# Two transformer blocks in one kernel: the values product of the differential attention inside the attention's own steps

## Chip, cores, metric

One core of a Trainium2 chip runs the whole program: TensorE (PE) for matmuls, VectorE (DVE), ScalarE (ACT), GpSimd (POOL), and SyncE (SP), which issues most DMAs. The metric is the time of one execution on the device in microseconds (us), lower is better.

## The reference, cut

Two blocks on 512 tokens of width 1024, in float32. What matters here is the second attention of the first block:

```python
proj = jnp.einsum('bsd,dn->bsn', h, w_in[l])
qa, ka, va, fa, za, qb, kb, vb, zb, gates = jnp.split(proj, SPLIT_POINTS, axis=-1)
...
qd = apply_rope(qb.reshape(b, s, DIFF_HEADS, 2, DIFF_QK_DIM).transpose(0, 2, 3, 1, 4), cos, sin)
kd = apply_rope(kb.reshape(b, s, DIFF_HEADS, 2, DIFF_QK_DIM).transpose(0, 2, 3, 1, 4), cos, sin)
vd = split_heads(vb, DIFF_HEADS)
yb = diff_attention(qd, kd, vd, lam)      # (softmax of map 0 - lam * softmax of map 1) v, causal
yb = rms_norm(yb, g_subln[l], SUBLN_EPS) * (1.0 - lam_init)
yb = merge_heads(yb) * jax.nn.silu(zb)
```

`vb` is the values product (512 x 1024 by 1024 x 512), `zb` the gate product of the same size. There are four heads of width 128, each with two maps of query-key width 64.

## The kernel before, in words

**Precision.** Every operand of a large product is split into a high part (a copy by ScalarE) and a low part (the rest, a subtraction by VectorE), and one product is three matmuls (`three`, lines 993 to 995). Weights come in halves of 128 x 1024 elements: SP loads a half into one of two raw buffers (`load_half`, which waits until the low part of the half that was there is made), ScalarE writes its high part into one of four slots (`split_hi`, which waits until TensorE has finished with the half four places earlier), VectorE the low part (`split_lo`). `next_hi(name, n)` and `next_lo(name, n)` split the half four places after half n of that phase.

**Order.** Each engine runs its own list in order, written by hand: there is no scheduler. Semaphores count. The `Plan` class (line 34) walks all phases once and gives each half the step after which its slot is free, and each result group its place in the four banks of `lin`.

**Queries and keys.** Before the attention come four groups of queries (`qb`) and four of keys (`kb`), 24 matmuls each. Each group c is rotated: ScalarE copies it by quarters (`t_b`), VectorE multiplies by the cosine (`t_a`), GpSimd by the sine (line 908), VectorE adds, ScalarE takes the high part (`rope_hi_part`) and VectorE the rest (`rope_lo_part`, line 2577). For the keys GpSimd then copies each head's rows to the other half of the partitions (`keys_twice`, line 861): head pairs 0 and 1 after the sine products of groups 6 and 7, pairs 2 and 3 behind them.

**Values.** `m_quarters("vb", ...)` (line 1114) then makes the values: for each of four weight halves, all four token tiles (tokens on the output's partitions), 96 matmuls. ScalarE copies each finished bank to `v_hl`, VectorE writes its rest (`vb_lo`, line 2599). ScalarE and VectorE also split the halves of `zb` in this time.

**The differential attention** has 16 steps w (head w // 4, query tile w % 4) and five more for its end. TensorE in step m (line 1231): `diff_scores(m)`, two maps, each a query-key product, a mask and a second query-key product, into the two banks of `sc`, each of which must have been read by the exponential of the step before; `diff_turn(m - 3)`, the transposes of the finished probabilities; a part of a *fill*; and, in steps 8, 12, 16 and 20, the values of a head (`diff_values`), which waits for all of `vb`. Before head h's first scores it waits for `rope_lo` at 5 + h and for `k_twice` of the head pair. VectorE in its loop (from line 2625): the rest of transposed probabilities, the two row maxima, reciprocals, the difference of the maps, and what is hung between. ScalarE: transposed probabilities' high part, two exponentials, copies and splits. GpSimd normalises.

**The fill** comes from the table `FILLING`, entries (phase, first group, first step, steps per group, groups). Before, it is `("zb", 0, 0, 7, 3)`: three groups of the gate product over seven steps each, one of eight parts (three matmuls) in most steps, two in each seventh. The fourth group follows the attention, then the sums of squares of the heads and the product of the merge gates.

Of the kernel before, what the change touches and what calls it, by code (L numbers as in the profile page):

```python
# [25 lines left out]
ACT = mybir.ActivationFunctionType  # L26
AX = mybir.AxisListType.X

P = 128
T = 512  # L30
NT = T // P
# [25 lines left out]
class Plan:  # L57
# [88 lines left out]
    def attention(self, name, kind, tiles, per_head, filling):  # L146

        for m in range(tiles + 5):
            if fill_ends(filling, m) is not None:
                at = filling_at(filling, m)  # L150
                phase, n = FILLING[filling][at.unit][0], FILLING[filling][at.unit][1] + at.group
                if phase == "vx":
                    if n < 3:
                        self.steps += 1
                    else:
                        self.group(phase, FILL_KIND[phase], 2)
                    self.half(phase)
                else:
                    self.group(phase, FILL_KIND[phase])
                    if phase not in ("out2g", "xo_a"):  # L160
                        self.half(phase)
                    elif n % 4 == 3:
                        self.half(phase, 2)
            if values_head(m) is not None:
                self.group(name, kind, per_head)


FILLING = {"fox": [("qa", 2, 0, 4, 2), ("ka", 2, 8, 4, 2), ("za", 0, 16, 5, 4)],
# [4 lines left out]
FILL_KIND = {"qa": "AD", "ka": "AD", "za": "A", "zb": "A", "qa2": "AD", "ka2": "AD", "out2g": "D", "xq": "AD",  # L173
             "vx": "AD", "xo_a": "D"}


# [70 lines left out]
def make_plan():  # L247
    p = Plan()
    p.m_crossed("va", "AD")
    p.t_halves("fa", "AD")  # L250
    p.t_halves("qa", "AD", 2)
    p.t_halves("ka", "AD", 2)
    p.attention("fox_pv", "AD", 32, 1, "fox")
    p.t_halves("qb", "AD", 4)
    p.t_halves("kb", "AD", 4)
    p.m_quarters("vb", "AD")
    p.attention("diff_pv", "A", 16, 1, "diff")
    p.t_halves("zb", "A")
    for _ in range(4):
        p.t_halves("gates", "A", 4)  # L260
        for _ in range(2):
            p.group("gates", "D", 2)
            p.half("gates")
    p.m_quarters("out1", "AD")
    p.m_pairs("out1", "AD")
    p.t_halves("glr", "AD")
    p.t_halves("qg", "A", 2)
    p.t_halves("kg", "A")
    p.group("gup", "D", 2)
    p.group("bias", "D")  # L270
    p.t_halves("kg", "A")
    p.m_quarters("vg", "A")
    p.t_halves("qa2", "AD", 2)
    for name, _ in BEHIND_LEVEL:
        p.t_halves(name, "A" if name == "rg" else "AD")
    p.m_quarters("va2", "AD")
    p.attention("moba_pv", "AD", 32, 1, "moba")
    p.m_products("out2", "D", 2)
    p.t_halves("kx", "AD", 8)
    p.m_quarters("vx", "AD", tiles=2)  # L280
    p.t_halves("xq", "AD", 4)
    p.attention("x_pv", "AD", 16, 2, "x")
    p.group("xo_a", "D")
    p.half("xo_a", 2)
    p.m_by_tiles("xo_b", "D")
    for _ in range(FF_CHUNKS):
        p.t_halves("mlp", "A", 8)
        p.seven_products("down")
    return p
# [47 lines left out]
def two_blocks_kernel(nc, a, out):  # L337
# [15 lines left out]
    with ExitStack() as ctx:  # L353
# [623 lines left out]
        def _(pe):  # L977
# [238 lines left out]
            def x_value_quarter(q):  # L1216
# [3 lines left out]
                for t in range(2):  # L1220
# [7 lines left out]
                    if q == 3 or t == 1:  # L1228
                        mm.then_inc(lin_step, 1)

            def attention(name, tiles, scores, turn, values):
                for m in range(tiles + 5):
                    if m < tiles:
                        scores(m)
                    if 0 <= m - 3 < tiles:
                        turn(m - 3)
                    at = filling_at(name, m)
                    if at is not None:
                        phase, n0, _, span, _ = FILLING[name][at.unit]
                        if phase == "out2g":  # L1240

                            ready = (lambda k: pe.wait_ge(y_lo_s, 9 + k)) if at.place == 4 else (lambda k: None)
                            m_product(phase, n0 + at.group, 4 * at.part // span, 4 * (at.part + 1) // span,
                                      B["y_hi"][:, 4:8, :], B["y_lo"][:, 0:4, :], ready=ready)
                        elif phase == "xo_a":
                            if n0 + at.group == 0:
                                pe.wait_ge(dve_evac, DN[G["x_pv"][2 * at.part + 1]])
                            m_product(phase, n0 + at.group, 4 * at.part // span, 4 * (at.part + 1) // span, hh, hl)
                        elif phase == "vx":
                            x_value_quarter(at.group)  # L1250
                        else:
                            t_product(phase, n0 + at.group, KT * at.part // span, KT * (at.part + 1) // span, hh, hl)
                    if values_head(m) is not None:
                        values(values_head(m))
# [85 lines left out]
                      lambda h: stacked_values(G["fox_pv"][h], G["va"][3], R0["fox"] + 4 * h + 4, h, values_of("va")))  # L1340
            for name in ("qb", "kb"):
                t_groups(name, 0, 4, hh, hl)
            m_quarters("vb", 0, 0, hh, hl)

            pe.wait_ge(c_cleared, 2)

            def diff_scores(w):
# [267 lines left out]
        def _(act):  # L1615
# [7 lines left out]
            def step(g, off=HERE):  # L1623
                act.wait_ge(lin_step, ST[g] + off.step)

            def bank(g, cols=T):
                return lin[:, g % 4, 0:cols]
# [11 lines left out]
            def next_hi(name, n, off=None):  # L1639

                split_hi(U[name][n] + SLOTS, off)
# [82 lines left out]
            def copy_lin(g, out, scale=1.0):  # L1724
                step(g)
                act.activation(out, bank(g), ACT.Copy, scale=scale).then_inc(act_evac, 1)
# [162 lines left out]
                    rope_hi_part(c - 1)  # L1889
                next_hi(("qb", "kb")[c // 4], c % 4)  # L1890
            rope_hi_part(7)
            for q in range(3):
                next_hi("vb", q)
            for t in range(NT):
                step(G["vb"][t])
                act.activation(B["v_hl"][:, t, 0:T], bank(G["vb"][t]), ACT.Copy).then_inc(act_evac, 1)

            def diff_exps(w):
                i, n = w % 4, P * (w % 4 + 1)
                if w >= 4:  # L1900
                    act.wait_ge(tr_done, R0["diff"] + w - 3)
                for m, buf in enumerate((B["p0"], B["px"])):
                    exponentials(S0["diff"] + 2 * w + m, buf[:, P_OFF[i]:P_OFF[i] + n], n)
                if w == 2:
                    next_hi("vb", 3)

            def diff_fill(k):
                copy_lin(G["zb"][k], B["z_b"][:, k, :])

            def split_y(n, k):  # L1910

# [6 lines left out]
            def diff_out(h):  # L1918
# [3 lines left out]
                if h == 0:  # L1922
                    act.wait_ge(ya_gated, 4)
                copy_lin(G["diff_pv"][h], B["y_1"][:, h, :])

            attention("diff", 16, lambda w: probs_hi(R0["diff"] + w, w, G["diff_pv"]), diff_exps, diff_out, diff_fill,
                      split=(lambda k: next_hi("zb", k),))
            act.wait_ge(act_evac, AN[G["diff_pv"][3]])
            head_squares(B["y_1"], lambda h: B["t_sq"][:, h, :], B["t_hi"])
            diff_fill(3)  # L1930
            next_hi("zb", 3)
            head_logs(0, lambda h: B["t_sq"][:, h, :], eps_n[:, 0:1])
            head_roots(0, lambda h: B["t_sq"][:, h, :])
# [368 lines left out]
        def _(dve):  # L2302
# [24 lines left out]
            def next_lo(name, n, off=None):  # L2327
                split_lo(U[name][n] + SLOTS, off)
# [265 lines left out]
                dve.tensor_tensor(x, x, B["t_b"][:, c % 2, :], ALU.add).then_inc(rope_done, 1)  # L2594
                next_lo(("qb", "kb")[c // 4], c % 4)
            rope_lo_part(7)
            for q in range(3):
                next_lo("vb", q)
            def vb_lo(t):
                after_scalar(G["vb"][t])  # L2600
                v = B["v_hl"][:, t, :]
                lo_part(v[:, T:2 * T], bank(G["vb"][t]), v[:, 0:T]).then_inc(dve_evac, 1)

            for t in range(NT - 1):
                vb_lo(t)

            def diff_max(w):
                for m in range(2):
# [16 lines left out]
            for w in range(16 + 8):  # L2625
                if 0 <= w - 5 < 16:
                    probs_lo(R0["diff"] + w - 5, w - 5)
                if w < 16:
                    diff_max(w)
                if w == 0:  # L2630
                    vb_lo(NT - 1)
                if 0 <= w - 1 < 16:
                    diff_invert(w - 1)
                if 0 <= w - 2 < 16:
                    difference(w - 2)
                if w == 3:
                    next_lo("vb", 3)
                if w >= 3 and fill_ends("diff", w - 3) is not None:
                    if fill_ends("diff", w - 3) == 2:
                        for k in range(4):  # L2640
                            split_y(k, k)
                    next_lo("zb", fill_ends("diff", w - 3))
            squares_lo(0, lambda h: B["t_sq"][:, h, :], B["t_hi"], B["t_lo"])
            next_lo("zb", 3)
            head_norms(0, B["y_1"], lambda h: B["t_sq"][:, h, :])
# [569 lines left out]
```

## Time and profile before

| | |
|---|---|
| median of 3 runs | 1194.9 us |
| lowest, highest | 1194.89, 1195.82 |
| span of the profiled execution | 1194.0 us |
| mean granted TensorE clock | 0.997 of full |
| TensorE busy | 1178.5 us, 99% |
| weight loads (beside the matmuls) | 984.1 us, 82% |
| VectorE busy | 742.4 us, 62% |
| ScalarE busy | 623.6 us, 52% |
| GpSimd busy | 158.6 us, 13% |

Times inside the span are us from its start. A timeline row gives start, length, engine, line, operation, output and inputs, and in brackets the idle time before it and the engine and tile that ended it. Matmuls overlap in the profile: their length is the time from start to modelled end, so the distance between starts tells the pace. The values product runs from 180.85 to 202.61, the attention from there to about 251.3, the fourth gate group to 256.8.

### The profile page before, as it was taken

The page shows a single profiled execution, that of the slowest core. Times are in us where ns is not written, and L with a number is a line of the kernel's source. Part 1 is how long each engine was busy: PE and PEld are TensorE (multiplying, and loading weights), DVE is VectorE, ACT ScalarE, POOL GpSimd, SP SyncE. Part 2 cuts the span into 40 slices and gives each one's busy share as a digit, 9 for nine tenths or more (in the row PEclk, how much of TensorE's full clock was granted, in tenths as well). Part 3 has the DMA queues.
Part 4 walks back from the last instruction along what each step waited for, and adds up shares of the span by engine and source line. Part 5 has one row for each costly group of instructions (what it writes and reads, how often), then busy time and mean ns, then how long its engine had stood idle before and what let it go on. Part 6 is the DMA issues. An engine that isn't in the chain of part 4 may idle for free.

```text
span 1194.0 us, 16132 instructions
## 1 busy us (share of the span) xinstructions
PE 1178.5 (99%) x6034; PEld 984.1 (82%) x6034; DVE 742.4 (62%) x1123; ACT 623.6 (52%) x1054; POOL 158.6 (13%) x255
## 2 busy tenths in 40 slices
PE   9999999999999999999999999999999999999997
PEld 7788887778888888888788898888898888888886
DVE  6667576755333475674387775455647659558478
ACT  5566785685332255532676554352455445464464
POOL 3233223410000021000133000010001010000010
PEclk9999999999999999999999999999999999999999
DMA  6422233113443543342112545221286553743732
GB/s 198 108 58 66 71 91 103 37 54 106 106 105 105 176 132 102 106 142 71 36 54 106 162 139 165 71 101 51 73 247 141 172 130 87 227 108 91 210 71 88
DMA packets 152139, 133.37 MB, mean 112 GB/s; under 512 B 5553, under 2 KB 124401, under 8 KB 152066
## 3 DMA queue, kind: packets, MB, share of 16 engines
q1 hardware_dynamic: 144688, 113.13, 31.6%
q0 software_dynamic: 4000, 13.67, 5.9%
q10 hardware_dynamic: 3378, 5.60, 1.5%
q8 instruction: 46, 0.75, 0.3%
q14 instruction: 27, 0.22, 0.1%
HBM read 115.55 MB, written 4.22 MB: 100 GB/s over the span
## 4 chain that ended last, share of the span: by engine, by line
PE 90%; DVE 5%; ACT 2%; DMA 1%; issue 1%; POOL 0%; DVEq 0%; ACTq 0%; POOLq 0%
PE lin L993 23%; PE lin L995 23%; PE lin L994 23%; PE tr L1175 2%; PE sc L994 2%; PE sc L995 2%; PE sc L993 2%; PE sc L1189 1%; PE sc L1185 1%; PE tr L1168 1%; PE tr L994 1%; PE tr L993 1%; PE tr L995 1%; DVE w_lo L2368 1%; PE lin L1213 1%
## 5 line engine op out<-in xcount | busy, mean ns | idle before, releaser
L993 PE MATMUL lin<-h_hi,w_hi 128*128 128x512 f32 (+1 forms) x824 | 318.0, 386 | 0.0
L995 PE MATMUL lin<-h_hi,w_lo 128*128 128x512 f32 (+1 forms) x824 | 310.5, 377 | 0.0
L994 PE MATMUL lin<-h_lo,w_hi 128*128 128x512 f32 (+1 forms) x824 | 310.4, 377 | 0.0
L2368 DVE TENSOR_TENSOR w_lo<-w_raw,w_hi 128x1024 fp32r<-128x1024 f32 x160 | 196.6, 1232 | 140.8 <-ACT w_hi L1637 139.7
L1637 ACT ACTIVATE w_hi<-w_raw 128x1024 fp32r<-128x1024 f32 x162 | 170.8, 1056 | 145.0 <-PE lin L995 48.6
L995 PEld LDWEIGHTS lin<-h_hi,w_lo 128*128 128x128 f32 x824 | 155.7, 189 | 28.5
L993 PEld LDWEIGHTS lin<-h_hi,w_hi 128*128 128x128 f32 x824 | 155.8, 189 | 27.2 <-issue 0.6
L994 PEld LDWEIGHTS lin<-h_lo,w_hi 128*128 128x128 f32 x824 | 156.1, 189 | 24.5
L2393 DVE TENSOR_REDUCE neg_max<-sc 128x1 f32<-128x128 f32 (+3 forms) x112 | 52.4, 478 | 55.4 <-PE sc L1189 35.5
L2368 DVE TENSOR_TENSOR u_lo<-u_raw,u_hi 128x256 fp32r<-128x256 f32 (+2 forms) x48 | 37.4, 779 | 68.6 <-ACT u_hi L2252 37.4
L993 PE MATMUL lin<-w_hi,h_hi 128*128 128x512 f32 x160 | 63.4, 397 | 0.0
L995 PE MATMUL lin<-w_hi,h_lo 128*128 128x512 f32 x160 | 62.5, 390 | 0.0
L994 PE MATMUL lin<-w_lo,h_hi 128*128 128x512 f32 x160 | 62.4, 390 | 0.0
L818 POOL TENSOR_SCALAR p<-p,rden 128x128 f32<-128x128 f32 (+1 forms) x80 | 46.8, 585 | 102.9 <-DVE rden L2397 102.7
L1675 ACT ACTIVATE p<-sc,neg_max 128x128 f32<-128x128 f32 (+1 forms) x80 | 42.0, 526 | 32.4 <-DVE neg_max L2393 32.1
L2247 ACT ACTIVATE u_raw<-lin 128x512 f32<-128x512 f32 x32 | 19.1, 596 | 70.0 <-PE lin L995 70.0
L1684 ACT ACTIVATE pt_hi<-tr 128x128 fp32r<-128x128 f32 (+1 forms) x80 | 34.7, 435 | 30.2 <-PE tr L1175 29.9
L2229 ACT ACTIVATE w_hi<-wd_b 128x1024 fp32r<-128x1024 f32 x32 | 33.5, 1058 | 29.9 <-PE lin L995 18.0
L2402 DVE TENSOR_TENSOR pt_lo<-tr,pt_hi 128x128 fp32r<-128x128 f32 (+1 forms) x80 | 38.6, 483 | 11.8 <-ACT pt_hi L1684 11.2
L2368 DVE TENSOR_TENSOR w_lo<-wd_b,w_hi 128x1024 fp32r<-128x1024 f32 x32 | 38.8, 1222 | 4.9 <-ACT w_hi L2229 4.9
L993 PE MATMUL sc<-w_hi,u_hi 128*128 128x512 f32 x96 | 37.4, 390 | 0.0
L994 PE MATMUL sc<-w_lo,u_hi 128*128 128x512 f32 x96 | 37.4, 390 | 0.0
(399 smaller groups left out, 2356.6 us busy)
## 6 DMA issues: line engine op xcount, KB each, us to landing
w_raw<-in_w_in SPq DMA_DIRECT2D x74, 512.0 KB, 3.9
w_raw<-in_w_up SPq DMA_DIRECT2D x32, 512.0 KB, 4.4
wd_b<-in_w_down SPq DMA_DIRECT2D x24, 512.0 KB, 5.3
w_raw<-in_w_out SPq DMA_DIRECT2D x16, 512.0 KB, 3.6
w_raw<-in_w_xkv SPq DMA_DIRECT2D x16, 512.0 KB, 3.9
x_m<-in_x SPq DMA_DIRECT2D x8, 512.0 KB, 5.6
w_raw<-in_w_branch SPq DMA_DIRECT2D x8, 512.0 KB, 4.2
w_raw<-in_w_xq SPq DMA_DIRECT2D x8, 512.0 KB, 3.9
```

The lines of the kernel that those rows point to most:

```text
L818: pool.tensor_scalar(p, p, rden[:, s:s + 1], 1.0, ALU.mult, ALU.mult).then_inc(s_norm, 1)
L993: pe.matmul(o, lh, rh, start=start, stop=False)
L994: pe.matmul(o, lh, rl, start=False, stop=False)
L995: return pe.matmul(o, ll, rh, start=False, stop=stop)
L1175: mm = pe.transpose(tr[:, r % 2, P * j:P * j + P], src(j), ident[:, :])
L1637: act.activation(w_hi[u % SLOTS][:, :], w_raw_of(u)[:, :], ACT.Copy).then_inc(w_hi_s, 1)
L1675: act.activation(p, sc[:, s % 2, 0:n], ACT.Exp, bias=neg_max[:, s:s + 1], accum_out=denom[:, s:s + 1]).then_inc(s_exp, 1)
L1684: act.activation(blocks(B["pt_hi"], h % 2, i), tr[:, r % 2, 0:P * (i + 1)].rearrange("p (j c) -> p j c", c=P), ACT.Copy)\
L2229: act.activation(w_hi[u % SLOTS][:, :], wd(place, part), ACT.Copy).then_inc(w_hi_s, 1)
L2368: return dve.tensor_tensor(out, x, as_f32(hi), ALU.subtract)
L2393: dve.reduce_max(neg_max[:, s:s + 1], sc[:, s % 2, 0:n], AX, negate=True).then_inc(s_max, 1)
L2402: dve.tensor_tensor(blocks(B["pt_lo"], h % 2, i), tr[:, r % 2, 0:P * (i + 1)].rearrange("p (j c) -> p j c", c=P), as_f32(blocks(B["pt_hi"] ...
```

## The change

The separate values product goes. `FILLING` for this attention becomes the values product in steps 0 to 7 (one unit a step) and three gate groups in steps 8 to 19 (four steps each, two parts a step, six matmuls). The new function `value_quarter(pair, q)` does weight half q for two token tiles: steps 0 to 3 for tiles 0 and 1, steps 4 to 7 for tiles 2 and 3. All four weight halves of `vb` stay in the four slots until steps 4 to 7, and the halves of `zb` are split after each of these. ScalarE copies the first two tiles' values after its exponentials of step 4 and the other two ahead of its exponentials of step 8; VectorE's rests come in its steps 5, 6 and 8. The rest of the order on each engine stays.

```diff
@@ Plan.attention
+                elif phase == "vb":
+                    if n % 4 == 3:
+                        self.group(phase, FILL_KIND[phase], 2)
+                    elif n > 3:
+                        self.steps += 1
+                    if n > 3:
+                        self.half(phase)
...
-           "diff": [("zb", 0, 0, 7, 3)],
+           "diff": [("vb", 0, 0, 1, 8), ("zb", 0, 8, 4, 3)],
@@ make_plan
-    p.m_quarters("vb", "AD")
@@ TensorE
+            def value_quarter(pair, q):
+
+                u = U["vb"][q]
+                split_done(pe, u)
+                wh, wl = slots(u, 2)
+                for t in (2 * pair, 2 * pair + 1):
+                    g, c = G["vb"][t], slice(P * t, P * t + P)
+                    if q == 0:
+                        claim(g)
+                    for k in range(2):
+                        f = 2 * q + k
+                        mm = three(bank(g), hh[:, f, c], hl[:, f, c], wh[:, k, :], wl[:, k, :], f == 0, f == 7)
+                    if q == 3 or (pair == 1 and t == 3):
+                        mm.then_inc(lin_step, 1)
...
+                        elif phase == "vb":
+                            value_quarter(*divmod(at.group, 4))
...
-            m_quarters("vb", 0, 0, hh, hl)
-
@@ ScalarE
-            for q in range(3):
-                next_hi("vb", q)
-            for t in range(NT):
-                step(G["vb"][t])
-                act.activation(B["v_hl"][:, t, 0:T], bank(G["vb"][t]), ACT.Copy).then_inc(act_evac, 1)
+            def vb_hi(pair):
+                for t in (2 * pair, 2 * pair + 1):
+                    step(G["vb"][t])
+                    act.activation(B["v_hl"][:, t, 0:T], bank(G["vb"][t]), ACT.Copy).then_inc(act_evac, 1)
+
+            def diff_hi(w):
+                probs_hi(R0["diff"] + w, w, G["diff_pv"])
+                if w == 4:
+                    vb_hi(1)
...
-                if w == 2:
-                    next_hi("vb", 3)
...
             def diff_fill(k):
-                copy_lin(G["zb"][k], B["z_b"][:, k, :])
+                if k == 3:
+                    vb_hi(0)
+                elif 4 <= k < 8:
+                    next_hi("vb", k - 4)
+                elif k >= 8:
+                    copy_lin(G["zb"][k - 8], B["z_b"][:, k - 8, :])
+
+            def diff_split(k):
+                if k >= 8:
+                    next_hi("zb", k - 8)
@@ VectorE
-            for q in range(3):
-                next_lo("vb", q)
...
-            for t in range(NT - 1):
-                vb_lo(t)
...
-                if w == 0:
-                    vb_lo(NT - 1)
+                if w in (5, 6):
+                    vb_lo(w - 5)
+                elif w == 8:
+                    for t in range(2, NT):
+                        vb_lo(t)
...
-                if w == 3:
-                    next_lo("vb", 3)
-                if w >= 3 and fill_ends("diff", w - 3) is not None:
-                    if fill_ends("diff", w - 3) == 2:
-                        for k in range(4):
-                            split_y(k, k)
-                    next_lo("zb", fill_ends("diff", w - 3))
+                if 6 <= w < 10:
+                    next_lo("vb", w - 6)
+                if w == 22:
+                    for k in range(4):
+                        split_y(k, k)
+                if w >= 11 and fill_ends("diff", w - 3) is not None:
+                    next_lo("zb", fill_ends("diff", w - 3) - 8)
```

## Rows read from the trace of the kernel before

**Rows 1.** The page, section 1: busy us, share of span, instructions.
```profile
PE 1178.5 (99%) x6034; PEld 984.1 (82%) x6034; DVE 742.4 (62%) x1123; ACT 623.6 (52%) x1054; POOL 158.6 (13%) x255
```
**Rows 2.** Waits of TensorE: total us, times, longest.
```profile
PE sc L1185 <- ACT p L1675: 2.0, 6, 0.6
PE tr L1175 <- DVE pt_lo L2402: 1.9, 2, 1.1
```
**Rows 3.** TensorE's timeline: the values product's ends, first scores, first fill.
```profile
180.85 0.39 PE L993 MATMUL lin<-w_hi,h_hi 128*128 128x512 f32 x1
...
202.61 0.22 PE L1185 MATMUL sc<-k_hh,q_st 128*128 128x128 f32 x1
...
203.15 0.45 PE L993 MATMUL lin<-h_hi,w_hi 128*128 128x512 f32 x1
```
**Rows 4.** Timeline of VectorE, ScalarE, GpSimd after the last key groups.
```profile
188.97 2.11 DVE L2368 TENSOR_TENSOR k_l<-t_a,k_hh 64x512 fp32r<-64x512 f32 x2
...
187.53 1.27 ACT L1670 ACTIVATE k_hh<-t_a 64x512 fp32r<-64x512 f32 x2 [1.71 <-DVE t_a L2594]
...
179.51 2.01 POOL L866 CAST k_hh<-k_hh 64x512 fp32r<-64x512 f32 x2
```
**Rows 5.** Timeline of VectorE and ScalarE at the first scores.
```profile
203.06 0.59 DVE L2393 TENSOR_REDUCE neg_max<-sc 128x1 f32<-128x128 f32 x2 [0.28 <-PE sc L1189]
...
203.38 0.37 ACT L1675 ACTIVATE p<-sc,neg_max 128x128 f32<-128x128 f32 x1
```
**Rows 6.** TensorE's timeline, attention: steps 1 to 2, 7 to 8, 16.
```profile
205.19 0.40 PE L995 MATMUL lin<-h_hi,w_lo 128*128 128x512 f32 x1
205.64 0.44 PE L1185 MATMUL sc<-k_hh,q_st 128*128 128x384 f32 x1
...
218.78 0.40 PE L995 MATMUL lin<-h_hi,w_lo 128*128 128x512 f32 x1
219.52 0.30 PE L1185 MATMUL sc<-k_hh,q_st 128*128 128x128 f32 x1 [0.34 <-ACT p L1675]
...
221.39 0.40 PE L993 MATMUL lin<-pt_hi,v_hl 128*128 128x512 f32 x1
...
240.88 0.40 PE L995 MATMUL lin<-h_hi,w_lo 128*128 128x512 f32 x1
242.41 0.41 PE L1175 MATMUL tr<-ident,p 128*128 128x128 f32 x2 [1.13 <-DVE pt_lo L2402]
```
**Rows 7.** TensorE's timeline in the second block, at a fall of the clock.
```profile
458.86 1.98 PE L1400 MATMUL lin<-g_lr,g_up 16*128 16x512 f32 x4
...
463.58 0.63 PE L993 MATMUL lin<-h_hi,w_hi 128*128 128x512 f32 x1
464.00 0.63 PE L994 MATMUL lin<-h_lo,w_hi 128*128 128x512 f32 x1
...
465.71 0.40 PE L995 MATMUL lin<-h_hi,w_lo 128*128 128x512 f32 x1
```
**Rows 8.** Windows: length, busy PE, PEld, DVE, ACT, POOL; then clock, DMA, GB/s.
```profile
462.00:463.00 1.00, 1.00 (x5) 0.82 (x4) 1.00 (x2) 0.00 (x0) 0.00 (x0) 0.65 0.12 44
...
1186.00:1186.50 0.50, 0.29 (x2) 0.00 (x0) 0.50 (x2) 0.00 (x0) 0.00 (x0) 1.00 0.00 0
...
1189.00:1189.50 0.50, 0.00 (x0) 0.00 (x0) 0.50 (x2) 0.00 (x0) 0.00 (x0) 0.84 0.97 393
```
**Rows 9.** Instructions on tile v_hl: duration ns min/median/max, first and last start.
```profile
L1896 ACT ACTIVATE v_hl<-lin x4: 597/598/599, 198.7 to 202.8; 128x512 fp32r<-128x512 f32 x4
L2368 DVE TENSOR_TENSOR v_hl<-lin,v_hl x4: 682/688/692, 199.7 to 203.6; 128x512 fp32r<-128x512 f32 x4
```
**Rows 10.** The page, sections 5 (weight splits) and 6 (weight loads).
```profile
L2368 DVE TENSOR_TENSOR w_lo<-w_raw,w_hi 128x1024 fp32r<-128x1024 f32 x160 | 196.6, 1232 | 140.8 <-ACT w_hi L1637 139.7
L1637 ACT ACTIVATE w_hi<-w_raw 128x1024 fp32r<-128x1024 f32 x162 | 170.8, 1056 | 145.0 <-PE lin L995 48.6
...
w_raw<-in_w_in SPq DMA_DIRECT2D x74, 512.0 KB, 3.9
```

More of the change, by code:

```diff
@@ L172 @@
            "x": [("xq", 4, 0, 2, 4), ("vx", 0, 8, 1, 4), ("xo_a", 0, 13, 2, 1), ("xo_a", 1, 15, 1, 6)]}
-FILL_KIND = {"qa": "AD", "ka": "AD", "za": "A", "zb": "A", "qa2": "AD", "ka2": "AD", "out2g": "D", "xq": "AD",
+FILL_KIND = {"qa": "AD", "ka": "AD", "za": "A", "vb": "AD", "zb": "A", "qa2": "AD", "ka2": "AD", "out2g": "D", "xq": "AD",
              "vx": "AD", "xo_a": "D"}
@@ L1924, in diff_out @@
                 copy_lin(G["diff_pv"][h], B["y_1"][:, h, :])
-            attention("diff", 16, lambda w: probs_hi(R0["diff"] + w, w, G["diff_pv"]), diff_exps, diff_out, diff_fill,
-                      split=(lambda k: next_hi("zb", k),))
+            attention("diff", 16, diff_hi, diff_exps, diff_out, diff_fill, split=(diff_split,))
             act.wait_ge(act_evac, AN[G["diff_pv"][3]])
             head_squares(B["y_1"], lambda h: B["t_sq"][:, h, :], B["t_hi"])
-            diff_fill(3)
+            diff_fill(11)
             next_hi("zb", 3)
```

## Prediction, made before the changed kernel was run

> **What bounds the kernel now.** I read the page first: TensorE is busy for 99% of the span [rows 1]. So only two things can move the time: matmul work, and places where TensorE's issue stops. The busy share hides small stops, since a matmul's modelled end (0.39 after its start) lies beyond the next one's start: the 96 matmuls from 180.85 to 202.61 come every 0.227 [rows 3]. The list of TensorE's waits names what stops it longest in all: six waits of the scores for an exponential and two of a transpose for pt_lo [rows 2], both in the differential attention. I therefore read TensorE's timeline there start to start. A larger step than 0.227 from the last matmul of a fill to the next instruction is a stop, then. The first is 205.19 to 205.64 (0.45, so 0.22 lost), step 7 to 8 loses 0.51 (218.78 to 219.52), the last loses 1.30 (240.88 to 242.41) [rows 6]. Between steps 1 and 16 there are eleven such spots, together **5.2 us**. They are short chains (scores, maximum on VectorE, exponential on ScalarE, next scores) beside a fill of only three matmuls (0.68).
>
> **What moves.** TensorE's instructions are the same in number and shape: 96 matmuls of the values product and 96 of the gate product's four groups. Before, the values product runs on its own from 180.85 to 202.61 [rows 3], 96 x 0.227 = 21.8. After, each of steps 0 to 7 carries 12 of its matmuls (2.72), steps 8 to 19 carry six of the gate product (1.36), step 20 none. Work itself: 0. (One fill block fewer, 0.1, is neglected.)
>
> **What it removes.** Up to 5.2 of stops, and about 0.4 for weight loads that stand open after a stop. Steps 1 to 8 lose 2.2 of the 5.2; fills of 2.72 cover these whole, since no one stop is over 0.51. Steps 9 to 16 lose 3.0. The one at step 10 (0.9; the smaller of the two waits for pt_lo, 1.9 - 1.1 = 0.8 [rows 2]) came from a weight split on VectorE (1.23 each) [rows 10] ahead of pt_lo. A split now comes again at steps 6 to 9, 14 and 18. The 1.30 at step 16 is a chain from scores(15), 2.4 long after these; the fill covers 0.68 more of it. So 5.6 go in full only if nothing new comes, and I book what stays as new stops, below.
>
> **What it adds: the start.** Nothing now stands between the last key group (issued until 180.85) and the attention. Two waits meet it. First, scores(0) waits for k_twice of head pair 0, GpSimd's copies, which start at 179.51 and last 2.01, until 181.52 [rows 4]. With some 0.13 of latency scores(0) starts at 181.65: **0.8 lost**. It lasts 0.54 (202.61 to 203.15 [rows 3]), the first quarter 2.8 (12 x 0.227 and an open load): TensorE is ready for scores(1) at 185.0. Second, scores(1) reuses a bank of sc and waits for the exponential of scores(0). That waits for a maximum that stands on VectorE's queue **behind the whole rotation of the last key group**. That group's chain starts only when TensorE ends it at 181: ScalarE copies it by quarters, GpSimd multiplies, VectorE adds, ScalarE takes the high part from 187.53 to 188.80, VectorE the rest from 188.97 until 191.08 [rows 4]. None of it depends on the values product; before, that product's 21.8 us hid it. So diff_max(0) starts at 191.05. From there on as in the trace: maximum to exponential 0.32, exponential 0.37 [rows 5], 0.15 to TensorE: scores(1) starts at 191.9. **Lost: 191.9 - 185.0 = 6.9.** The whole of ScalarE's and GpSimd's queue behind it is idle in this time; nothing gains from it. Later heads need rope_lo and k_twice too; by step 4 (about 203) all are done.
>
> **What it adds: the clock.** In this trace the granted clock falls twice. After the last matmul (ended 0.3 after 1186.0) it begins to fall inside 1189.0 to 1189.5, 3 us into idleness [rows 8]. After 2.7 us of six thin matmuls (16 or 32 rows, from 458.86) it falls from full (2.4 GHz) to half (1.2 GHz) inside 462 to 463 and is back at 465.71, where a matmul takes 0.40 again, not 0.63: 3.4 us low (0.65 granted inside 462 to 463 puts the fall at 462.3) [rows 7, 8]. Matmuls come at 0.42 to 0.43 then instead of 0.227 [rows 7]; some eight of them, **1.6 lost**. A stop of 6.9 is over twice as long as the idleness of the first case, so I expect a fall, paid by steps 1 and 2, where TensorE is the bound. Bounds: 0 (no fall) and 3 (low for 6 us). I take 1.6, the one row with work behind it.
>
> The Trainium skill, "TensorE: Matmul & The Clock Gate" (Part 1, The HAM clock gate), says that idleness puts the array to half clock and activity frees it, with no step between, and puts the price at the low time times a half. By that rule the 3.4 us cost 1.7, and the sum would be 0.1 higher; it speaks against any layout that opens a long gap. This trace agrees on the two levels; no row shows a gap of 7 us in mid-kernel.
>
> **What it adds: step 8.** Steps 4 to 9 now carry the value evacuations, one weight split a step on ScalarE and one on VectorE. All four slots hold the values' weights until steps 4 to 7, so the gate weights are split then; the load of the third waits for the first one's rest on VectorE in step 6, and takes 3.9 [rows 10]. From step 6 on: maximum to 1.7, value rest 0.69 [rows 9], difference 0.4, split rest 1.2: raw buffer free at 3.9, filled at 7.9. With steps 6 and 7 of 4.2 and 4.1 that is 0.4 before step 8. ScalarE stands at that split (1.06) [rows 10] until 0.7 into step 8, then probs_hi 0.2, then two value copies of 0.60 each [rows 9] (0.5 apart): 1.9 to 2.0. VectorE's value rest 0.7: 2.7, TensorE 2.85. diff_values(0) waits for it. TensorE is ready there at 2.2 (before, 219.52 to 221.39 = 1.87, with 0.25 of stop and three matmuls fewer [rows 6]). Lost: 0.65, up to 1.1 when the load takes 4.4. I take **0.85**. Behind it exps(8) is late as well, but has all of values(0) to catch up. Bounds 0 (no queueing) and 3 (each of steps 5 to 8 a split's length late).
>
> **Stops that stay.** Step 10: VectorE still makes the last gate split, transpose 0.2 late. Step 12: 0.1. Step 16: 1.30 - 0.68 = 0.6. About **0.95**, with 0.3 for open loads after stops. From step 20 on everything is as before: the third gate group ends where the values of head 3 begin, as now, and TensorE goes on through the same fourth group.
>
> **Sum.** -5.6 + 0.8 + 6.9 + 1.6 + 0.85 + 0.95 = **+5.5**. The profiled span of 1194.0 becomes 1199.5. The median of the runs shown, 1194.9, is 0.9 above the span: **1200.4**.
>
> **Rivals.**
> A. The clock stays at full: the same without 1.6, 1198.8. For it: the small stops before never lowered it. Against it: the fall at 1189 after 3 us. 14%.
> B. ScalarE and VectorE clog in steps 5 to 9: splits that once lay beside the values product now stand ahead of exponentials. If each of three steps is a split rest (1.2) late less some slack, +3: 1203.4. For it: splits ahead of pt_lo already cost 0.9 once. Against it: steps of 3.5 to 4.2 where ScalarE has 2.7 to 3.5 of work. 10%.
> C. The other side, faster: the start doesn't stop TensorE, as it would if the rotation's rest for the last group were not ahead of the first maximum. Then -5.6 + 0.8 + 1.8 = -3.0, and with the step 8 stop absent too -3.8: 1191.1 to 1191.9. It decides at a start that costs under 3.0 with the clock's part, so at a maximum that begins before 187. Against it: VectorE's order is fixed in the program and its last rest ends at 191.08. 6%.
> D. It does less than that on both sides: part of the chain is early by 3 us because nothing else loads the engines, and the clock stays: 1194 to 1197. 6%.
>
> **How the numbers follow.** The forecast (start 7.7 with a fall of the clock) gets 64%. What a measurement of this kernel can tell from no change is about 0.2%, 2.4 us: slower is above 1197.3, faster below 1192.5. Forecast, A and B are slower: 0.88. C is faster: 0.06. D is same: 0.06. Range: the forecast's unknown parts (clock 0 to 3, step 8 0 to 3) reach from 1197.9 to about 1203.5; B ends there too. I take 1197.2 to 1203.8, which leaves out C, most of D and the ends of B.
>
> **What would show it.** TensorE's list of waits headed by scores (L1185's helper) for an exponential, one wait of some 7 us near 185; the first neg_max of the attention at 191; granted clock 0.5 for some 3 us about 190 to 195; steps 2 to 7 without stops; one stop of half to one us ahead of the first values product; the gap at the transpose of step 16 about half as long. It is wrong if the first maximum starts before 187, if the wait at scores(1) is under 3, or if stops of over 1 us each stand in steps 4 to 15.

## The result and the profile after

The changed kernel takes **1199.95 us** (median of 5 runs, 1199.66 to 1202.29) against 1194.9: the ratio is 1.0044, 95% interval 1.0031 to 1.0057. The profiled execution has a span of 1200.5, 6.5 over that of the kernel before (1194.0); it is the longest of the five, its own time being 1202.29.

I compare one stretch in all kernels: from the start of the last matmul of the last key group to the start of the first head-sum matmul. It holds all that the change touches. Before it is 180.63 to 256.81, 76.18 us; after it is 180.94 to 262.95, **82.01, 5.83 more**. Of the remaining 0.7 of the span, 0.3 lies ahead of the stretch and 0.4 behind it.

TensorE's waits after (total us, times, longest), to set beside [rows 2]:

```profile
PE sc L1191 <- ACT p L1696: 7.5, 3, 6.6
...
PE sc L1191 <- POOL k_hh L872: 0.8, 1, 0.8
PE tr L1181 <- DVE pt_lo L2434: 0.4, 1, 0.4
...
PE lin L999 <- DVE v_hl L2400: 0.3, 1, 0.3
```

Of the six waits of [rows 2] for an exponential, four (1.2 in all) lay in this attention and two (0.9) in the second block; the two are still there, and one wait of 6.6 has taken the place of the four. A new one is for GpSimd's copies, and the two for pt_lo (1.9) have become one of 0.4. TensorE's timeline around the first scores, beside [rows 3]:

```profile
180.94 0.39 PE L1001 MATMUL lin<-h_hi,w_lo 128*128 128x512 f32 x1
182.09 0.30 PE L1191 MATMUL sc<-k_hh,q_st 128*128 128x128 f32 x1 [0.76 <-POOL k_hh L872]
...
185.28 0.39 PE L1001 MATMUL lin<-w_hi,h_lo 128*128 128x512 f32 x1
192.26 0.58 PE L1191 MATMUL sc<-k_hh,q_st 128*128 128x256 f32 x1 [6.59 <-ACT p L1696]
...
195.04 0.63 PE L999 MATMUL lin<-w_hi,h_hi 128*128 128x512 f32 x1
195.47 0.63 PE L1000 MATMUL lin<-w_lo,h_hi 128*128 128x512 f32 x1
```

The last key group is followed 1.15 later by scores(0), then the first quarter, then nothing from 185.5 to 192.26. What ran meanwhile on VectorE and ScalarE, beside [rows 4, 5]:

```profile
189.29 2.11 DVE L2400 TENSOR_TENSOR k_l<-t_a,k_hh 64x512 fp32r<-64x512 f32 x2
191.43 0.49 DVE L2425 TENSOR_REDUCE neg_max<-sc 128x1 f32<-128x128 f32 x2
...
191.75 0.37 ACT L1696 ACTIVATE p<-sc,neg_max 128x128 f32<-128x128 f32 x1 [2.63 <-DVE neg_max L2425]
```

The rest of the rotated last key group ends at 191.40 and the maximum starts at 191.43, though its scores had been there since 182.9. The windows (length, busy time of five engines, granted clock, DMA), as in [rows 8]:

```profile
190.00:191.00 1.00, 0.00 (x0) 0.00 (x0) 0.99 (x2) 0.00 (x0) 0.94 (x2) 0.90 0.35 62
...
194.00:195.00 1.00, 1.00 (x3) 0.76 (x3) 0.59 (x2) 0.90 (x4) 0.20 (x1) 0.50 0.00 0
197.00:198.00 1.00, 1.00 (x4) 0.77 (x4) 0.00 (x0) 0.00 (x0) 0.00 (x0) 0.68 0.00 0
467.00:468.00 1.00, 1.00 (x3) 0.08 (x1) 1.00 (x1) 0.00 (x0) 0.00 (x0) 0.64 0.97 371
```

The clock falls to half at 190.8 and is back at 197.6 (from the shares 0.90 and 0.68). Of these 6.8 us, 5.3 lie behind the wait, where TensorE works: matmuls come every 0.43 there. Half of 5.3 would be 2.6; start to start, from scores(1) to scores(2), 6.06 stand against the 3.6 that the same instructions take at full clock in e9 below, so **2.5** is lost. The fall near 462 that the kernel before has comes at 467 here.

### The profile page after: what moved, and what is told of

It reads as the page before. It is cut to its first block, busy times and chain, and to the rows that moved or that the text cites. A ratio compares the mean times of both kernels' runs of the same rounds, so it can differ in the third digit from the quotient of the medians.

```text
span 1200.5 us, 16133 instructions
## 1 busy us (share of the span) xinstructions
PE 1180.1 (98%) x6034; PEld 984.8 (82%) x6034; DVE 742.1 (62%) x1123; ACT 623.5 (52%) x1054; POOL 161.2 (13%) x255
## 4 chain that ended last, share of the span: by engine, by line
PE 90%; DVE 6%; ACT 2%; issue 1%; DMA 1%; POOL 0%; DVEq 0%; POOLq 0%; ACTq 0%
PE lin L999 23%; PE lin L1001 23%; PE lin L1000 23%; PE tr L1181 2%; PE sc L1001 2%; PE sc L999 2%; PE sc L1000 2%; PE sc L1195 1%; DVE w_lo L2400 1%; PE sc L1191 1%; PE tr L1174 1%; PE tr L999 1%; PE tr L1001 1%; PE tr L1000 1%; PE lin L1219 1%
## 5 line engine op out<-in xcount | busy, mean ns | idle before, releaser
L2434 DVE TENSOR_TENSOR pt_lo<-tr,pt_hi 128x128 fp32r<-128x128 f32 (+1 forms) x80 | 38.5, 483 | 10.9 <-ACT pt_hi L1705 10.2
L1001 PE MATMUL sc<-w_hi,u_lo 128*128 128x512 f32 x96 | 37.4, 389 | 0.0
```

Of the source, the lines that this page charges most:

```text
L1001: return pe.matmul(o, ll, rh, start=False, stop=stop)
L2434: dve.tensor_tensor(blocks(B["pt_lo"], h % 2, i), tr[:, r % 2, 0:P * (i + 1)].rearrange("p (j c) -> p j c", c=P), as_f32(blocks(B["pt_hi"] ...
```

## The experiments

Times are medians beside the kernel before on the same chip; "stretch" is the one defined above, from the profile.

| kernel | median | before | ratio, 95% interval | stretch | against 76.18 |
|---|---|---|---|---|---|
| changed | 1199.95 | 1194.9 | 1.0044 (1.0031 to 1.0057) | 82.01 | +5.83 |
| e1 busy gap | 1200.23 | 1194.87 | 1.0044 (1.0030 to 1.0058) | 79.58 | +3.40 |
| e2 three ahead | 1194.49 | 1194.87 | 0.9996 (0.9987 to 1.0005) | 78.41 | +2.23 |
| e3 maxima first | 1192.14 | 1194.87 | 0.9978 (0.9969 to 0.9987) | 73.75 | -2.43 |
| e4 two ahead | 1196.53 | 1194.87 | 1.0012 (1.0003 to 1.0021) | 77.78 | +1.60 |
| e5 three ahead, late splits | 1193.31 | 1194.58 | 0.9984 (0.9975 to 0.9993) | 74.24 | -1.94 |
| e6 one ahead, maxima first | 1191.28 | 1194.58 | 0.9970 (0.9959 to 0.9982) | 72.80 | -3.38 |
| e7 busy gap again | 1200.17 | 1194.58 | 1.0043 (1.0029 to 1.0057) | 79.71 | +3.53 |
| e8 changed again | 1200.93 | 1195.64 | 1.0042 (1.0028 to 1.0056) | 82.41 | +6.23 |
| e9 half gap | 1199.85 | 1195.64 | 1.0041 (1.0027 to 1.0055) | 79.74 | +3.56 |
| e10 value rests later | 1192.20 | 1195.64 | 0.9965 (0.9952 to 0.9979) | 71.99 | -4.19 |

**e3: is the wait queue order, or data?** TensorE's list stays as in the changed kernel.

```diff
@@ VectorE, rotation
             for c in range(8):
                 g = G["qb"][0] + c
+                if c == 7:
+                    diff_max(0)
                 after_scalar(g)
...
                 dve.tensor_tensor(x, x, B["t_b"][:, c % 2, :], ALU.add).then_inc(rope_done, 1)
+                if c == 7:
+                    diff_max(1)
@@ ScalarE, rotation
                     rope_hi_part(c - 1)
+                if c == 7:
+                    diff_exps(0)
                 next_hi(("qb", "kb")[c // 4], c % 4)
             rope_hi_part(7)
+            diff_exps(1)
```

> The changed kernel with the row maxima and exponentials of steps 0 and 1 put ahead of the last parts of the last key group's rotation on VectorE and ScalarE; TensorE's order is untouched. Theory (the wait is queue order on VectorE, not data): scores(1) starts near 185.6 instead of 192.3, 1 us or so of waiting is left at scores(2), the clock stays at full: 1192.5 to 1194, 1 to 2.5 under the kernel before. Rival (scores(1) waits for something else that is ready only at 192, such as GpSimd's copies of the later keys): 1199 to 1200.

Measured 1192.14, 0.4 below the range of the theory and far from the rival's 1199 to 1200; 7.8 under the changed kernel. The first maximum now starts at 183.04 instead of 191.43. The wait of 6.6 is gone from the list; what is left of it is 0.4, at scores(2):

```profile
183.04 0.48 DVE L2428 TENSOR_REDUCE neg_max<-sc 128x1 f32<-128x128 f32 x2
...
188.57 0.39 PE L1001 MATMUL lin<-w_hi,h_lo 128*128 128x512 f32 x1
189.37 0.44 PE L1191 MATMUL sc<-k_hh,q_st 128*128 128x384 f32 x1 [0.41 <-ACT p L1696]
```

So the wait was order on two queues alone; the data of the last key group was needed by nobody at that point. The clock stays at full in the stretch. It is also 2.7 faster than the kernel before: the fuller fills do bring what they should once the start is right.

**e2, e4: cover instead of order.** The first three (two) quarters of the values go ahead of scores(0), and everything behind moves forward by as many steps.

```diff
-           "diff": [("vb", 0, 0, 1, 8), ("zb", 0, 8, 4, 3)],
+           "diff": [("vb", 3, 0, 1, 5), ("zb", 0, 5, 5, 3)],
...
+            for q in range(3):
+                value_quarter(0, q)
             pe.wait_ge(c_cleared, 2)
```

In e4 the table has `("vb", 2, 0, 1, 6), ("zb", 0, 6, 4, 3)` and `range(2)`.

> The changed kernel with the first three quarters of the values product (36 matmuls, 8.2 us) between the last key group and scores(0), the other five in steps 0 to 4, the gate groups in steps 5 to 19. Theory (the loss is TensorE arriving before the last key group's rotation is through VectorE): the waits of 0.8 and 6.6 and the fall of the clock go, in all 9.4 us: 1190.5 to 1191.5, 3.4 to 4.4 under the kernel before. Rival (the loss lies in crowding ScalarE and VectorE with splits and value copies inside the steps): these stay inside the steps, so 1196 or more.

> As the run with three quarters ahead, with two (24 matmuls, 5.5 us), the gate groups in steps 6 to 17. Theory: the wait for k_twice is covered, scores(1) waits 6.75 + 0.92 - 5.5 = 2.2 us, too short to lower the clock: 1192.5 to 1193.5, some 2 over the run with three ahead. Rival (any wait there lowers the clock): 1194.3 or more.

The start behaves as the theory says: no wait at scores(0) or (1) with three, 2.2 at scores(1) with two (2.2 was expected), and no fall of the clock behind that. Both times miss the theory all the same, by 3.0 each; that of e4 (1196.53) lies where its rival had it (1194.3 or more), though without the fall of the clock that the rival named. In e2, at step 6 (TensorE, then ScalarE):

```profile
208.45 0.40 PE L1001 MATMUL lin<-h_hi,w_lo 128*128 128x512 f32 x1
210.41 0.44 PE L1191 MATMUL sc<-k_hh,q_st 128*128 128x384 f32 x1 [1.55 <-ACT p L1698]
...
213.07 1.08 PE L1181 MATMUL tr<-ident,p 128*128 128x128 f32 x4 [1.45 <-DVE pt_lo L2438]
...
207.59 1.06 ACT L1660 ACTIVATE w_hi<-w_raw 128x1024 fp32r<-128x1024 f32 x1 [2.58 <-DMA w_raw<-in_w_in]
```

ScalarE stands 2.6 us at a weight half on its way, ahead of the exponentials that TensorE needs. The part that I had given the rival, crowding inside the steps, is real here: two stops of 1.7 each, and in this profile, which is the longest of its eleven executions, the clock is at half from 212.1 to 219.0 behind them. In e4 transposes stop by 1.1 and 1.0 at steps 7 and 8, the gate groups end at step 17, and so steps 18 and 19 have no fill, and the values of head 3 wait for the last pt_lo:

```profile
249.06 0.60 PE L1181 MATMUL tr<-ident,p 128*128 128x128 f32 x4
251.22 0.47 PE L999 MATMUL lin<-pt_hi,v_hl 128*128 128x512 f32 x1 [1.56 <-DVE pt_lo L2438]
```

**e5: was it the early splits?** e2 with the third and fourth gate split later.

```diff
+                if w in (2, 3, 6, 8):
+                    next_hi("vb", (2, 3, 6, 8).index(w))
...
-                if 3 <= w < 7:
-                    next_lo("vb", w - 3)
+                if w in (3, 4, 7, 9):
+                    next_lo("vb", (3, 4, 7, 9).index(w))
```

(The first is at the end of `diff_exps`; value rests in steps 2, 3, 5 and 6.)

> The run with three quarters ahead, with one more edit: ScalarE splits the third and fourth gate half after its exponentials of steps 6 and 8 instead of steps 4 and 5, VectorE in 7 and 9 instead of 5 and 6, and takes the values' rests one a step. Theory (that run's two stops of 1.7 at steps 6 and the fall of the clock behind them came from ScalarE standing 2.6 us at a weight half still on its way, ahead of exps(5)): ScalarE has no wait for a load in the steps, the two stops go, the clock stays at full in the attention: 1190.5 to 1192.5, and the stretch from the last key group to the head sums is 2 to 4 shorter than with the early splits. Rival (the fills of one or two parts a step from step 5 on are too short, as before the change): stops of the same sum elsewhere, 1194 to 1195.

The two stops went, the clock stays at full in the stretch, which is 4.2 shorter than in e2, and ScalarE has no wait for a load left. The time, 1193.3, is 0.8 above the range: the rival has its share, since stops of 0.4 (step 6), 0.5, 0.2 and 1.0 (step 8), 0.3 (step 10) and 1.3 (step 16, as before the change) stand beside fills of one or two parts a step.

**e1, e7, e9: what does the clock cost?** Matmuls whose result nobody reads, ahead of scores(1): 27 in e1 and e7, 14 in e9.

```diff
+                if w == 1:
+                    pe.wait_ge(tr_lo, R0["fox"] + 32)
+                    for n in range(27):
+                        pe.matmul(tr[:, n % 2, :], hh[:, 0, 0:P], hl[:, 0, :], start=True, stop=True)
```

> The changed kernel with 27 extra matmuls of 128x512 (6.1 us of issue, on a free bank, result unused) ahead of scores(1), so that TensorE is not idle in its 6.6 us wait; the maximum it waits for comes when it came. Theory (the wait lowers the clock): the matmuls behind the wait run at 0.227 and not at 0.43, the granted clock stays at full, and the time is 1.6 to 2.0 us under the changed kernel's 1199.95: 1198.0 to 1198.4, 3.1 to 3.5 over the kernel before. Rival (the low clock costs nothing because TensorE would wait for exponentials anyway): 1199.9.

> The kernel with matmuls in the gap once more, since its executions spread from 1197.4 to 1201.0. Theory: stretch from the last key group to the head sums 81.5 as in its first profile, against 83.9 in the changed kernel, with the clock at full in it; what differs between executions is the fall near 460 that the kernel before has too, so 1197.5 to 1199.5. Rival (the clock falls in the attention in most executions, in spite of the matmuls): half clock near 190 to 197 in the profile, 1200 to 1201.

> The gap filled by 14 matmuls instead of 27, so that TensorE works 3.2 us longer and is idle for 3.4 us ahead of scores(1). Theory (idleness lowers the clock): if the fall needs about as long as after the program's last matmul (3 us), the clock falls late or not in the attention; the stretch from the last key group to the head sums is 79.6 to 81, the median 1198 to 1200. Rival (any wait of over 2 us lowers it): half clock from the end of the wait on, stretch 82.

> The changed kernel itself, unedited, beside the kernel with matmuls in the gap on one chip, since the medians of that kernel (1200.2, twice) don't show the 2.4 us that its profiles show against the profile of the changed kernel. Theory (the low clock costs about 2 us in every execution): 1199.7 to 1200.3 again, with the wait of 6.6 and half clock behind it, granted mean 0.995. Rival (the profile of the changed kernel was an unusually dear one, and the stretch from the last key group to the head sums is mostly shorter): the stretch is 80.5 or less, not 82.0.

In the profiles of all three the clock stays at full in the stretch; e9, TensorE and then windows:

```profile
185.33 3.33 PE L1376 MATMUL tr<-h_lo,h_hi 128*128 128x512 f32 x14
192.07 0.38 PE L1191 MATMUL sc<-k_hh,q_st 128*128 128x256 f32 x1 [3.41 <-ACT p L1700]
...
190.00:194.00 4.00, 1.93 (x11) 1.67 (x12) 2.63 (x7) 1.61 (x7) 1.72 (x3) 1.00 0.52 135
194.00:198.00 4.00, 4.00 (x21) 3.11 (x21) 1.35 (x4) 1.29 (x6) 0.96 (x4) 1.00 0.00 0
```

scores(1) starts 11.3 us after the last key matmul, as in the changed kernel, so the wait is the same, and the stretch is 2.3 to 2.4 shorter than the changed kernel's (2.7 to 2.8 against e8). e8 shows the fall once more, longer:

```profile
187.00:188.00 1.00, 0.00 (x0) 0.00 (x0) 0.97 (x3) 0.00 (x0) 0.94 (x2) 1.00 0.08 22
188.00:189.00 1.00, 0.00 (x0) 0.00 (x0) 1.00 (x2) 0.88 (x2) 0.94 (x2) 0.50 0.00 0
...
198.00:199.00 1.00, 1.00 (x7) 0.67 (x5) 0.00 (x0) 0.00 (x0) 0.00 (x0) 0.88 0.00 0
```

Half clock from 188.0 to 198.2, 5.7 of it behind the wait. So in the profiles the price is shown: 2.3 to 2.8. The medians don't show it. e1 and e7 stand at 1200.2, where their theories gave 1198.0 to 1198.4 and 1197.5 to 1199.5; e7's is in the range of its rival (1200 to 1201), without the half clock that the rival named in the profile. e9 (1199.85, stretch 79.74) is inside both ranges of its theory. e8 (1200.93) is 0.6 above its range, beside a kernel before at 1195.64; its stretch of 82.41 is no shorter, so its rival is out.

The profile of each kernel is of one execution, and not a typical one: in e1, e7 and e9 it is the fastest of the five (1197.4, 1197.8, 1197.7; the others up to 1201.2), in the changed kernel and in e8 the slowest. What the others did isn't seen. In e9 their granted means are 0.995 and 0.996, near the changed kernel's 0.995, against 0.998 in the profile, so the clock may have fallen there. In e1 and e7 they are 0.996 to 0.999, and one of 1199.1 has 0.999, so the clock isn't all that took time. That the low clock costs the changed kernel's median 2 us is therefore **not shown**; that it costs the profiled executions that much is.

**e6, e10: a version that beats both.** One quarter ahead (covers GpSimd's copies), the maxima of e3 (the first one operation later), gate groups in steps 7 to 18, the value copies one step earlier and the gate splits behind the exponentials of steps 4, 5, 7 and 9.

```diff
-           "diff": [("vb", 0, 0, 1, 8), ("zb", 0, 8, 4, 3)],
+           "diff": [("vb", 1, 0, 1, 7), ("zb", 0, 7, 4, 3)],
...
+            for q in range(1):
+                value_quarter(0, q)
...
+                if w in (4, 5, 7, 9):
+                    next_hi("vb", (4, 5, 7, 9).index(w))
```

> What the runs point to: one quarter of the values ahead of scores(0), covering the wait for k_twice; the maxima and exponentials of steps 0 and 1 inside the last key group's rotation; gate groups in steps 7 to 18; the value copies one step earlier and the gate splits spread over ScalarE's steps 4, 5, 7 and 9. Theory: of the 5.2 us of stops before about 1.2 stay (step 12, step 16, one at a split): 1190 to 1191, 4 to 5 under the kernel before. Rival (VectorE is the next bound in steps 0 to 10): 1192 or more, no better than maxima first alone.

> The kernel with one quarter ahead and the first maxima early, with one more edit: VectorE makes the rests of the second pair of value tiles in step 8, behind the maxima, instead of in step 7. Theory (its stop of 1.05 at step 8, a transpose waiting for pt_lo, came from these two rests of 0.69 standing ahead of pt_lo of the fourth transpose): the stop goes, and diff_values(0) waits at most 0.2: 1190.0 to 1190.6, 4.3 to 4.9 under the kernel before. Rival (the wait moves to diff_values(0) in full, as in the changed kernel): 1191 to 1191.5.

e6 takes 1191.28, 0.3 above what was expected, 0.3% under the kernel before. Its largest stop is a transpose at step 8, 1.05 start to start, behind two value rests on VectorE. e10 moves these (`(4, 4, 7, 7)` to `(4, 4, 8, 8)`) and the stop goes. The waits of e6, then of e10:

```profile
PE tr L1181 <- DVE pt_lo L2441: 1.3, 2, 0.9
```

```profile
PE tr L1181 <- DVE pt_lo L2441: 0.4, 1, 0.4
```

The stretch shrinks by 0.8, and diff_values(0) loses 0.15. The median, 1192.2, is 1.6 above its range and above the rival's 1191.5 too, but the kernel before was at 1195.64 in that comparison too; that e10 is faster than e6 isn't shown: by the ratios (0.9965 and 0.9970) they can't be told apart. Both are clearly faster than the kernel before.

## Why the prediction was right, point by point

| term | predicted | measured |
|---|---|---|
| stops and open loads removed | -5.6 | none of those of steps 1 to 8 is left |
| scores(0) waits for k_twice | 0.8 | 0.92 |
| scores(1) waits for the first exponential | 6.9 | 6.75 |
| half clock behind it | 1.6 | 2.5 |
| step 8, diff_values(0) | 0.85 | 0.42 (e8: 0.67) |
| stops that stay (steps 10, 12, 16) | 0.95 | 0.29 + 0.15 + 0.61 |
| sum | +5.5 | stretch +5.83, median +5.05 |

Measured values are distances of starts less the usual pace, in the profile. -5.6 and the measured terms give +6.0; the stretch has 5.83. The -5.6 itself is no measurement, but e3 bears it out without any clock in it: its own stops (0.91, 0.57, 0.56, 0.28, 0.15, 0.61) and -5.6 give -2.5, and its stretch has -2.43.

Some of the prediction's own numbers don't add up. The stops that stay are 0.2 + 0.1 + 0.6 = 0.9, or 1.2 with the open loads, and not 0.95. Its bounds (clock and step 8 at 3 each) reach to 1203.95, not 1203.5. And only four of the six waits for an exponential were in this attention; the stops of 5.2 were read start to start and don't hang on that.

**The start** was the core of it and came out step by step: GpSimd's copies, then VectorE's queue, with the last key group's rest ahead of the first maximum (predicted at 191.05, seen at 191.43, where the whole timeline is 0.3 later). Four kernels bear it out: e3 removes it by order alone, e2 and e5 by cover, and e4, with 5.5 us of cover, leaves the 2.2 expected.

**The clock** fell as forecast, but the term was mis-sized: I took the 3.4 us at half clock of the one row with work behind it; it is 6.8 us (5.3 of it under work) here and 10.2 (5.7) in e8, 2.5 and 2.6 lost instead of 1.6. The bounds, 0 and 3, held it. Rival A (no fall) is out for the profiled executions.

The rule of the Trainium skill, "TensorE: Matmul & The Clock Gate" (Part 1, The HAM clock gate), that the price is the low time times a half, agrees with the trace where TensorE has work: 5.3 low, 2.5 lost start to start, 2.4 by the difference of stretches to e1.

**Step 8** came by the path described. The third gate half landed 0.5 before the step instead of 0.4 (ScalarE had stood 0.47 for it) and was split from 221.02. TensorE was ready 2.2 after the step's start, as booked, although the prediction's own rows (1.87 - 0.25 + three matmuls) give 2.3. But ScalarE's copies ended 1.7 into the step instead of 1.9 to 2.0, VectorE took the two rests one right behind the other (1.29 for both) and ended at 2.5 instead of 2.7, and diff_values(0) started at 2.6 instead of 2.85. With 0.2 added for a slower load that didn't come, the 0.85 was twice the stop; "half to one us" was just missed.

```profile
223.50 0.40 PE L1001 MATMUL lin<-h_hi,w_lo 128*128 128x512 f32 x1
224.15 0.47 PE L999 MATMUL lin<-pt_hi,v_hl 128*128 128x512 f32 x1 [0.25 <-DVE v_hl L2400]
...
246.34 0.40 PE L1001 MATMUL lin<-h_hi,w_lo 128*128 128x512 f32 x1
247.18 0.41 PE L1181 MATMUL tr<-ident,p 128*128 128x128 f32 x2 [0.43 <-DVE pt_lo L2434]
```

The second pair is step 16: 1.30 before [rows 6], 0.61 after, the 0.6 forecast. The chain behind scores(15) is as long as it was, and the fill covers 0.68 more of it. The transpose at step 10, forecast 0.2 late, is 0.29 late (229.28 to 229.83, where 0.26 is the pace), and 0.28 in e8.

**Rival B** (crowding) didn't happen in the changed kernel, but it was no idle rival: e2 paid it as soon as the splits moved into shorter steps. **C** is what e3 makes true, with the place it named: the first maximum ahead of the last rest. It found 1192.1 where C had given 1191.1 to 1191.9.

That the median came within 0.45 of the forecast is partly luck. The profiled span was forecast at 1199.5 and is 1200.5: 0.3 of the error lies in the stretch (mostly the clock, 0.9 dearer, and step 8, 0.4 cheaper) and 0.7 outside it, where the prediction booked nothing. The prediction put the median 0.9 above the span, as before the change; after it the median lies 0.55 below, since the profiled execution was the longest of five, and that takes the error back.

## What to carry to other kernels

A block of matmuls that looks like plain work may be the cover of a chain on other engines: before moving it, follow each wait behind it back to the queue entry it comes from, and count what stands ahead on that queue. When the cover must go, look first whether the waiting operation can be put ahead in the queue (e3: 7.8 us by moving four calls) before buying new cover. Work spread into steps must fit the shortest of them on every engine; an operation that waits for a transfer belongs behind the operations that TensorE waits for.

## What the runs showed of the hardware

Neither the fall of the clock nor its length follows from the length of the wait alone. In waits of 6.6 it fell 5.1 us after the end of the last matmul (changed kernel) and 2.1 after it (e8), and stayed low for 6.8 and 10.2 us; in e9's wait of 3.4 it stayed at full; in e2 it fell for 6.8 us after two stops of only 1.7, with light steps around them. Executions of one kernel differ in it: the fall near 460 is in the profiles of before, after, e2, e3, e4, e5 and e10 and not in those of e1, e6, e7, e8 and e9, although e8 is the changed kernel again. The kernel before takes about 1194.5 at a granted mean of 0.998 and 1195.8 at 0.996. A single time is thus uncertain by over a microsecond. The stretch in a profile shows where time goes in one execution; e1, e7 and e9 show that its gain need not be in the median.
